# Prefix chunks of a gated delta rule: 16x16 diagonal blocks inverted by row operations on GpSimd, products only for the levels 16, 32 and 64

## The diff under test

The blocks of 16x16 on the diagonal are inverted another way, and the doubling starts at 16: three levels of products are left (16, 32, 64), and GpSimd multiplies with three masks. A (two heads a square) is written to DRAM and its blocks are read back, one block a partition (64 partitions, 256 numbers each; the upper triangles through a copy that transposes). `invert_blocks` does 15 row operations on all blocks at once, each one multiplication and one subtraction that wait for each other, on GpSimd for the chunks 1 to 6 and on VectorE for chunk 0. The inverses and their transposes go to DRAM and come back as 128 partitions by 16x16; eight ACT copies with a scale that is 1 on the block's own partitions and 0 elsewhere place them in D (`expand`). This runs two chunks ahead. `kt`'s scaled copy moves from DVE to ACT (eight copies of one head for two of four heads), kv has four buffers for three and mats three for two, the SSD pieces of the chunks 0 and 1 are done while the first blocks are inverted, and the list of steps is another. The small tiles lie in first_chunk, whose load now waits for the last `expand`.

```diff
-def prefix_phase(nc, tab, con, lean, scratch, sums, S, h, first_kv, first_xb, first_chunk, ps):
-    c, HH, LEVELS = C, HG // 2, 7
-    NL = LEVELS - 1
+def prefix_phase(nc, tab, con, lean, scratch, sums, level_blocks, block_inverses, S, h, first_kv, first_xb, first_chunk, ps):
+
+    c, HH, LEVELS, FIRST_LEVEL = C, HG // 2, 3, 4
+    B = 1 << FIRST_LEVEL
+    NBLK, NQ_ = c // B, 2 * HH * (c // B)
...
-        kv = [first_kv] + [sb(f"f_kv{i}", [P, KT + VT, c]) for i in (1, 2)]
+        kv = [first_kv] + [sb(f"f_kv{i}", [P, KT + VT, c]) for i in (1, 2, 3)]
...
-        mats = [sb(f"f_mats{i}", [P, LEVELS, HH, c]) for i in range(2)]
+        mats = [sb(f"f_mats{i}", [P, LEVELS, HH, c]) for i in range(3)]
+        own_block = sb("f_own_block", [P, NBLK])
+        lent = first_chunk[:, :, :].rearrange("p m n -> p (m n)")
+        small, turned, outer = (lent[:, i * B * B:(i + 1) * B * B].rearrange("p (i j) -> p i j", j=B) for i in range(3))
+        inverse = lent[:, 3 * B * B:5 * B * B].rearrange("p (t i j) -> p t i j", t=2, j=B)
+        compact = lent[:, 5 * B * B:5 * B * B + 4 * HH * B].rearrange("p (q j) -> p q j", j=B)
...
+        def ssd(n):
+
+            return [("bt", n)] + [(kind, n, s) for kind, s in (("ssd", 0), ("ssd", 1), ("acc", 0), ("ssd", 2), ("acc", 1), ("ssd", 3), ("acc", 2), ("acc", 3))]
+
         def steps():
 
-
-            first = [("kt", 0), ("vt", 0), ("dec", 0), ("G", 0)]
-            order = first
-            for n in range(NLEAN):
-                beside = [[] for _ in range(2 * NL)]
-                for s, (at, sum_at) in enumerate(((1, 3), (3, 7), (7, 10), (10, 11))):
-                    beside[at].append(("ssd", n, s))
-                    beside[sum_at].insert(0, ("acc", n, s))
-
-                setup = [("bt", n)] + ([("KS", n - 1)] if n else [])
-                if n:
-                    for at, kind in ((2, "VN"), (4, "SU")):
-                        beside[at].append((kind, n - 1))
-                if n < NLEAN - 1:
-                    for at, kind in ((5, "kt"), (6, "vt"), (8, "dec"), (9, "G")):
-                        beside[at].append((kind, n + 1))
-                order = order + [("begin", n)] + setup
-                for l in range(NL):
-                    order = order + [("X", n, l)] + beside[2 * l] + [("ch", n, l)] + beside[2 * l + 1]
-            return order + [(kind, NLEAN - 1) for kind in ("KS", "VN", "SU")]
+            def level(n, l):
+                return [("X", n, l)], [("ch", n, l)]
+
+            s0, s1 = ssd(0), ssd(1)
+            order = [("kt", 0), ("vt", 0), ("dec", 0), ("G", 0)] + s0[0:3] + [("dec", 1)] + s0[3:5] + [("G", 1)] + s0[5:7] + [("invert", 0), ("kt", 1)] + s0[7:] + [
+                ("vt", 1), ("dec", 2)] + s1[0:4] + [("G", 2)] + s1[4:] + [("expand", 0)]
+            for l in range(LEVELS):
+                order = order + [("X", 0, l), ("ch", 0, l)]
+            order = order + [("expand", 1)]
+            for n in range(1, NLEAN):
+                bt, ssd0, ssd1, acc0, ssd2, acc1, ssd3, acc2, acc3 = ([x] if n > 1 else [] for x in ssd(n))
+                X, ch = ([[(kind, n, l)] for l in range(LEVELS)] for kind in ("X", "ch"))
+                KS, VN, SU = ([(kind, n - 1)] for kind in ("KS", "VN", "SU"))
+                if n == NLEAN - 1:
+                    order = order + X[0] + bt + ssd0 + ch[0] + KS + ssd1 + X[1] + acc0 + VN + ch[1] + SU + ssd2 + X[2] + acc1 + ch[2]
+                    order = order + [("KS", n)] + ssd3 + acc2 + [("VN", n)] + acc3 + [("SU", n)]
+                    continue
+                further = n + 2 < NLEAN
+                dec, G = ([(kind, n + 2)] if further else [] for kind in ("dec", "G"))
+                order = order + X[0] + bt + ssd0 + ch[0] + dec + acc0 + ssd1 + X[1] + G + acc1 + ch[1] + KS + ssd2 + X[2] + acc2 + ssd3
+                order = order + VN + ch[2] + [("expand", n + 1)] + SU + acc3 + [("kt", n + 1), ("vt", n + 1)]
+            return order
...
+        def invert_blocks(eng, step, n, before):
+
+            eng.wait_ge(small_in, 32 * (n + 1))
+            if n:
+                eng.wait_ge(inverse_out, 16 * n)
+            result = inverse[0:NQ_, 0, :, :]
+            flat = result.rearrange("p i j -> p (i j)")
+            eng.tensor_copy(small[NQ_ // 2:NQ_, :, :], turned[NQ_ // 2:NQ_, :, :].rearrange("p i j -> p j i")).then_inc(step, 1)
+            eng.wait_ge(step, before + 1)
+            eng.memset(flat, 0.0).then_inc(step, 1)
+            eng.wait_ge(step, before + 2)
+            eng.memset(flat[:, 0:B * B:B + 1], 1.0).then_inc(step, 1)
+            for k in range(B - 1):
+                rows, cols = B - 1 - k, k + 1
+                shape = [NQ_, rows, cols]
+                product = outer[0:NQ_, 0:rows, 0:cols]
+                eng.wait_ge(step, before + 3 + 2 * k)
+                eng.tensor_tensor(product, small[0:NQ_, k + 1:B, k:k + 1].to_broadcast(shape), result[:, k:k + 1, 0:cols].to_broadcast(shape), ALU.mult).then_inc(step, 1)
+                eng.wait_ge(step, before + 4 + 2 * k)
+                eng.tensor_tensor(result[:, k + 1:B, 0:cols], result[:, k + 1:B, 0:cols], product, ALU.subtract).then_inc(step, 1)
+            eng.wait_ge(step, before + 1 + 2 * B)
+            eng.tensor_copy(inverse[0:NQ_, 1, :, :], result.rearrange("p i j -> p j i")).then_inc(inverted, 1)
...
+            def load_kv(n):
+                if n >= 4:
+                    sp.wait_ge(m_KS, 2 * (n - 3))
+                sp.dma_start(kv[n % 4][:, :, :], scratch[KT0:KT0 + KT + VT, :, n * c:(n + 1) * c].rearrange("m p n -> p m n")).then_inc(kv_in[n % 4], 16)
+
+            def load_sums(n):
                 if n >= 2:
                     sp.wait_ge(m_dec, 2 * (n - 1))
                 sp.dma_start(sel[n % 2][3 * H:3 * H + 3, :, :], sums[:, n * c:(n + 1) * c].rearrange(
                     "(a h) n -> a h n", a=3)[:, HS:H, :]).then_inc(sums_in[n % 2], 16)
+
+            def load_xb(n):
                 if n >= 2:
                     sp.wait_ge(m_xT, 4 * (n - 1))
-                if n == 0:
-                    continue
                 for s in range(4):
                     g, j = divmod(4 * n + s, NLEAN)
                     cols = slice(j * c, (j + 1) * c)
                     sp.dma_start(xb[n % 2][:, s, 0:4, :], scratch[4 * g:4 * g + 4, :, cols].rearrange("m p n -> p m n")).then_inc(xb_in[n % 2], 16)
                     sp.dma_start(xb[n % 2][:, s, 4, :], scratch[BT0 + g, :, cols]).then_inc(xb_in[n % 2], 16)
 
+            def send_blocks(n):
+                sp.wait_ge(v_AT, n + 1)
+                sp.dma_start(level_blocks[n].rearrange("(a r) -> a r", a=HH)[:, 0:c * c].rearrange("a (i j) -> i a j", j=c), AT[:, :, :]).then_inc(AT_out, 16)
+                sp.wait_ge(AT_out, 16 * (n + 1))
+                if n:
+                    sp.wait_ge(inverted, n)
+                own = level_blocks[n].rearrange("(q r) -> q r", q=HH * NBLK)[:, 0:B * c].rearrange("q (i j) -> q i j", j=c)[:, :, 0:B]
+                sp.dma_start(small[0:NQ_ // 2, :, :], own).then_inc(small_in, 16)
+                sp.dma_start(turned[NQ_ // 2:NQ_, :, :], own).then_inc(small_in, 16)
+
+            def bring_inverses(n):
+                sp.wait_ge(inverted, n + 1)
+                sp.dma_start(block_inverses[n].rearrange("t q e -> q t e"), inverse[0:NQ_, :, :, :].rearrange("q t i j -> q t (i j)")).then_inc(inverse_out, 16)
+                sp.wait_ge(inverse_out, 16 * (n + 1))
+                if n:
+                    sp.wait_ge(a_D, n)
+                of = block_inverses[n].rearrange("t q e -> (t q e)")
+                sp.dma_start(compact[:, :, :], bass.AP(tensor=of.tensor, offset=of.offset, ap=[[B, P], [NBLK * B * B, 4 * HH], [1, B]])).then_inc(compact_in, 16)
+
+            load_sums(0)
+            load_kv(1)
+            load_sums(1)
+            load_xb(1)
+            send_blocks(0)
+            load_sums(2)
+            load_kv(2)
+            send_blocks(1)
+            bring_inverses(0)
+            load_kv(3)
+            for n in range(NLEAN):
+                if n and n + 1 < NLEAN:
+                    load_xb(n + 1)
+                if n + 1 < NLEAN:
+                    bring_inverses(n + 1)
+                if n + 2 < NLEAN:
+                    send_blocks(n + 2)
+                if n and n + 3 < NLEAN:
+                    load_kv(n + 3)
+                if n + 3 < NLEAN:
+                    load_sums(n + 3)
             sp.dma_start(con["selT"][3 * H:3 * H + 3, :, 0:CF], sums[:, LP:LP + CF].rearrange("(a h) n -> a h n", a=3)).then_inc(chunk_in, 16)
+            sp.wait_ge(a_D, NLEAN)
             sp.dma_start(first_chunk[:, :, :], scratch[:, :, LP:LP + CF].rearrange("m p n -> p m n")).then_inc(chunk_in, 16)
             sp.wait_ge(chunk_in, 32)
...
-                if kind == "begin":
-                    pe.wait_ge(p_mat, LEVELS * n + 1)
-                    if n:
-                        pe.wait_ge(v_sub, 12 * n)
```

(125 more changed lines are left out.)

65 lines of the change are left out of this document (29 added, 36 removed).

## The program it belongs to

```python
def gdn_segment(q, k, v, g, beta, S0):
    ...
    def step(S, inp):
        qc, kc, vc, gc, bc = inp
        gcum = jnp.cumsum(gc, axis=-1)
        seg = gcum[..., :, None] - gcum[..., None, :]
        decay = jnp.exp(jnp.where(incl, seg, -jnp.inf))
        kb = kc * bc[..., None]
        amat = jnp.where(strict, jnp.einsum('bhik,bhjk->bhij', kb, kc) * decay, 0.0)
        rhs = jnp.concatenate([vc * bc[..., None], kb * jnp.exp(gcum)[..., None]], axis=-1)
        sol = lax.linalg.triangular_solve(eye + amat, rhs, left_side=True, lower=True, unit_diagonal=True)
        u, w = sol[..., :GDN_DV], sol[..., GDN_DV:]
        v_new = u - jnp.einsum('bhik,bhkv->bhiv', w, S)
        ...
        S = S * jnp.exp(last)[..., None, None] + jnp.einsum(
            'bhjk,bhjv->bhkv', kc * jnp.exp(last[..., None] - gcum)[..., None], v_new)
        return S, o
```

## Where the time went without the edit

| what | value |
|---|---|
| time, median of 3 runs (lowest to highest) | 1189.51 us (1186.46 to 1191.82) |
| span of the profiled execution, slowest core | 1155.7 us (all cores: 1142.4 to 1155.7) |
| PE busy | 1061.1 us (92%) |
| DVE busy | 710.9 us (62%) |
| ACT busy | 471.5 us (41%) |
| POOL busy | 322.0 us (28%) |
| mean granted TensorE clock of the cores | 0.961 to 0.973 |
| first and last record of tile f_D (the squares of inverses) | 577.5 us, 820.5 us |

### One profiled run, no edit

One profiled execution on the slowest core, in us unless ns is written; L12 is line 12 of the kernel. 1 busy time (PEld: TensorE's weight loads), 2 busy tenths in 40 slices (PEclk: granted clock), 3 DMA queues, 4 the chain that ended last, 5 costly groups with the idle time before them and its releaser, 6 DMA issues. The chain is left out here.

```text
span 1155.7 us, 22748 instructions; the slowest of 8 cores (1142.4 to 1155.7 us)
## 1 busy us (share of the span) xinstructions
PE 1061.1 (92%) x8550; PEld 1000.5 (87%) x8557; DVE 710.9 (62%) x1579; ACT 471.5 (41%) x1048; POOL 322.0 (28%) x409
## 2 busy tenths in 40 slices
PE   3988899998999999969779999999789898999997
PEld 2988899998999999968768888888668688999997
DVE  4897576673766787647257777777397854134421
ACT  4545354542554645355544434443335431022210
POOL 0134445341345555121042221122051530001100
PEclk9989899998999999999989999999798989999999
DMA  7013434441442432779642321240310036999870
GB/s 232 5 34 93 147 120 126 129 138 37 135 135 77 151 115 93 224 241 344 200 120 83 83 71 33 63 95 2 82 60 20 1 126 230 317 332 341 303 255 20
DMA packets 89509, 156.44 MB, mean 135 GB/s; under 512 B 17986, under 2 KB 53058, under 8 KB 88250
## 3 DMA queue, kind: packets, MB, share of 16 engines
q1 hardware_dynamic: 89402, 154.99, 42.8%
HBM read 130.27 MB, written 24.70 MB: 134 GB/s over the span
## 5 line engine op out<-in xcount | busy, mean ns | idle before, releaser
L565 PE MATMUL c_ps<-h_hi,pwh 128*128 128x262 f32 (+1 forms) x952 | 274.9, 289 | 10.7 <-ACT c_first_w L706 5.0
L565 PE MATMUL c_ps<-h_lo,pwh 128*128 128x262 f32 (+1 forms) x952 | 272.2, 286 | 0.0
L565 PE MATMUL c_ps<-h_hi,pwl 128*128 128x262 f32 (+1 forms) x952 | 272.2, 286 | 0.0
L565 PEld LDWEIGHTS c_ps<-h_hi,pwh 128*128 128x128 f32 x952 | 182.2, 191 | 12.2 <-DVE pwl L870 6.1
L565 PEld LDWEIGHTS c_ps<-h_lo,pwh 128*128 128x128 f32 x952 | 182.6, 192 | 0.0
L565 PEld LDWEIGHTS c_ps<-h_hi,pwl 128*128 128x128 f32 x952 | 182.1, 191 | 0.0
L905 DVE SCALAR_TENSOR_TENSOR p_flat<-p_flat,p_cw 128x1047 f32<-128x1047 f32 x102 | 138.9, 1363 | 0.1
L1931 POOL TENSOR_TENSOR f_mats<-f_AT,c_levels 128x512 f32<-128x512 f32 x49 | 60.3, 1265 | 150.3 <-DVE f_AT L1875 150.3
L870 DVE TENSOR_TENSOR pwl<-pw,pwh 128x512 fp32r<-128x512 f32 x68 | 64.0, 942 | 55.2 <-ACT pwh L694 54.8
L1907 DVE TENSOR_TENSOR f_D<-f_D,c_ps 128x128 f32<-128x128 f32 (+1 forms) x336 | 69.6, 270 | 38.7 <-PE c_ps L1758 38.3
L706 ACT ACTIVATE p_flat<-c_ps 128x262 f32<-128x262 f32 x96 | 35.8, 385 | 83.6 <-PE c_ps L565 83.6
(11 more groups left out here) (498 smaller groups left out, 2354.5 us busy)
## 6 DMA issues: line engine op xcount, KB each, us to landing
projected<-c_O SPq DMA_DIRECT2D x36, 522.0 KB, 4.7
pw<-in_w_in SPq DMA_DIRECT2D x72, 256.0 KB, 3.9
c_first_w<-in_w_own SPq DMA_DIRECT2D x21, 512.0 KB, 6.2
o_w<-in_w_own SPq DMA_DIRECT2D x21, 512.0 KB, 9.9
c_xb<-projected SPq DMA_DIRECT2D x17, 256.0 KB, 4.2
f_kv<-projected SPq DMA_DIRECT2D x4, 1024.0 KB, 6.9
t_w<-in_w_up SPq DMA_DIRECT2D x8, 512.0 KB, 13.8
o_kl<-projected SPq DMA_DIRECT2D x2, 1792.0 KB, 13.8
```

The costliest lines, as they stand in the source:

```text
L565: ins = pe.matmul(out, l[s % RING][:, k, :], r[b][:, j, k, :], start=(begins and k == 0 and a == 0), stop=(k == HK - 1 and a == 2), skip_g ...
```

## Timing with the edit

Faster: a run takes 2.8% less time than it did.

The kernel went from 1189.46 us to 1156.19 us (medians of 4 runs each): 0.9717 of the time before, 95% interval 0.9690 to 0.9744, 33 us faster. In a later comparison it went from 1157.15 to 1127.73 us, 0.9738 (0.9714 to 0.9762). In that one the medians hold one execution of each kernel in the chip's slower state, in which the cores of a die run at a lower clock and take some 5 to 8% longer; without them the medians are 1157.0 and 1126.6 us, 30 us apart.

What follows compares the result with a forecast made beforehand. The prediction took the GpSimd and DRAM loop (22 to 28 us) as limit, 25 us a chunk: six chunks save 47 us, the start costs perhaps 10 plus 5, the last chunk shortens; net about 40, so 1150 us, range 1126 to 1178.

Steps and rivals of the forecast that it cites:

- PE sets the pace of a chunk, and 80 of 258 passes go: Prefix chunks: PE, busy 31.9 of 32.8 us, sets the pace; dropping three levels saves about 10 us, leaving PE about 23.
- The loop of inversion and DRAM trips: Prefix chunks: GpSimd inversion of 16 us plus three DRAM trips of 6 to 12 us, so 25 us a chunk.
- Six chunks save 8 us each, 47 us: Prefix phase: six chunks each get about 8 us shorter, 47 us together.
- the start costs 10 to 15: Start of the prefix phase: chunk 0's inversion and trips expose perhaps 10 us, the first GpSimd inverse perhaps 5 more.
- The wait for the first GpSimd inverse: Start of the prefix phase: waiting for GpSimd's first inverse costs perhaps 5 us.
- The way to slower: Prefix chunks: GpSimd's small operations cost far more beside busy DVE, 50 us a chunk, kernel about 1290 us; slower 0.09.
- the rival: The way to slower, its price taken from GpSimd's copies of 3 columns at 1.21 us in the projection; slower 0.09.

## Afterwards

### Why the prediction was right, and which of its steps missed

The prediction was a gain of about 40 us; measured were 33 us in the first comparison and 30 us in the second, in which the kernel before takes 1157 us.

The main cause: three of six levels of products fall out of each chunk. With the three levels put back as work (the products of the first level done four times over) and all the rest of the change kept, the kernel took 1197.3 us, 1.035 of the kernel before, for 0.974 with them away: the levels are worth some 70 us, and everything else in the change together costs some 38 us of it back. The period of a chunk shows it: 33.2 us before, 26.4 after, 36.3 with the levels back; PE records 260, 188 and 260.

**PE sets the pace of a chunk, and 80 of 258 passes go.** Right in the mechanism; the count is 76, as the first transposition has 4 passes and not 8 (the whole trace has 8019 PE records for 8550, 531 fewer; seven times 76 are 532). A chunk's window has 188 records, a few of them at an edge and counted in both windows that meet there, and PE is busy for 23.8 of its 26.4 us; 23 us of work for PE alone was forecast. The other 2.5 us are short waits of PE for copies of ACT and a product of DVE (in the chunk of 704.8 to 731.2 us 1.2 us for f_kw, 0.7 for f_bt, 0.6 for f_wx).

**The loop of inversion and DRAM trips, 22 to 28 us, becomes the limit, so a chunk takes 25 us.** The size was right and the role was wrong. A round takes 23 us: 12.7 us of inversion (16 forecast, from 0.27 us and 1.95 ns a column, which makes 0.39 us of 63 columns where 0.30 were measured) and some 10 us of trips (6 to 12 forecast). But it is shorter than the chunk and hidden: with 1 row operation for 15 on GpSimd the phase took 227.1 us for 228.0 and the kernel was not faster (1129.1 us for 1127.7), and in the changed kernel the queue that sends A to DRAM waited for it, with the trip before done, for 5.2 and 5.5 us in the last two rounds. It is not hidden by much. With each multiplication of the inversion done three times, the inversion took 23.1 us and the round 33.4 us, the kernel took 1179.4 us, 1.019 of before, and the gain was gone. That the forecast of 25 us came near 26.4 was luck: the limit it was taken from is not the one that holds.

**Six chunks save 8 us each, 47 us, and the start costs 10 to 15.** A chunk saves 6.8 us (33.2 to 26.4), and the start costs more than forecast. Two errors of the stretches below cancel for the most part, and that the sum comes near 40 us is partly luck. Put together from core 2's two traces:

| stretch | before, us | after, us | change |
|---|---|---|---|
| first A to the first product of chunk 0 | 5.3 | 38.0 | +32.7 |
| first product of chunk 0 to that of chunk 6 | 198.0 | 138.3 | -59.7 |
| from there to the next phase's first scan_mat | 59.9 | 51.7 | -8.2 |
| sum | 263.2 | 228.0 | -35.2 |

The chunks 0 and 1 now have no SSD work beside them (chunk 0's three levels take 13.7 us, bare), because that work was moved into the start; that makes the second row larger than six times 6.8 us and the first row larger by the same work. What was mis-sized for itself is the start: PE was busy for 23.6 of its 38.6 us, at a mean granted clock of 0.82, between the two levels (1.2 and 2.4 GHz), where the chunks have 1.00. After the longest of PE's waits, 8.5 us, a pass that took 0.38 us before it takes 0.61. 7.7 us of the start are DVE's inversion of chunk 0, which ran from 594.0 to 604.0 us and stood in DVE's list ahead of a copy that PE waited 8.5 us for: with 1 of its 15 row operations the phase was 7.7 us shorter and the kernel took 1119.7 us, 0.968 of before. That DVE's list would hold PE was not in the prediction. The wait for the first GpSimd inverse, 5 us in the prediction, did not come: ACT never waits for an inverse in the changed kernel, and PE waits 2.1 and 2.6 us for the ACT copies that place the first two.

**The way to slower: GpSimd's small operations at over a microsecond beside a busy DVE, as its copies of 3 columns in the projection.** It did not come, but its mechanism is in the trace, in four of the six inversions, once in each. Timeline of the kernel after, DVE and POOL together:

```profile
703.18 1.22 DVE L1958 TENSOR_TENSOR c_S<-c_S,t_EL 128x1024 f32<-128x1024 f32 x1
703.29 1.19 POOL L1668 TENSOR_TENSOR c_chunk<-c_chunk 64x28 f32<-64x28 f32 x1
704.56 0.25 POOL L1670 TENSOR_TENSOR c_chunk<-c_chunk 64x28 f32<-64x28 f32 x1
...
708.54 0.30 POOL L1668 TENSOR_TENSOR c_chunk<-c_chunk 64x64 f32<-64x64 f32 x1
```

28 columns take 1.19 us where they start beside DVE's product of the state, whose two inputs both lie in SBUF, and end when that ends; a moment later 28 columns take 0.25 us. Beside DVE's instructions that read PSUM (those that write f_D, f_vb, f_wx, with c_ps as an input) they keep their 0.2 to 0.3 us, and in a chunk of the prefix phase those are 48 of DVE's 50. The copies of 3 columns that the rival took its price from are the same case: in the kernel before, one that starts at 196.17 us takes 1.28 us beside a DVE instruction on p_flat and p_cw, both in SBUF, that runs from 196.10 for 1.30 us, and the shortest takes 0.18 us. So "a busy DVE" was too wide a condition. The Trainium skill, "SBUF — State Buffer", section "Who interferes with whom", says that a DVE instruction with two SBUF inputs contends with a GpSimd instruction that reads SBUF, and one with at most one such input, outside the 2-port perf modes, does not; the trace agrees, with 1.19 us against 0.25.

**What the spans hid.** The traces at the time of the result had spans of 1155.7 and 1153.0 us. In the last stage, whose code the change leaves alone, the first trace of the changed kernel had a granted clock of 0.81, between the two levels, and 221 passes in 30 us, and the trace of before 1.00. Run again in a later comparison, the changed kernel had 1.00 there, 264 passes in 30 us, and 1127.7 us against 1157.2 of the kernel before; from the next phase's first scan_mat to the end it took 305.7 us, for 306.4 before the change and 332.9 in the first trace. So the change does not slow the last stage. All four executions of the changed kernel in the first comparison had mean clocks of 0.912 to 0.936, those behind the later 1126.6 us 0.950 to 0.965, and they took 30 us more; the kernel before took 32 us more in the first comparison than in the later one, but its clocks in those executions are not on record. Why they were held at 0.81 no run here shows. The Trainium skill, "TensorE: Matmul & The Clock Gate", section "Seeing it yourself", describes a peak-current limit that takes a die to 13/16 of its clock, 0.8125, when three or more of its cores run dense matmuls; the 0.81 of the first trace is that number, on all eight cores, but in the later execution all eight cores ran the same stage at 1.00, so it does not follow from the load alone, and the measurement decides.

Left open: what of the 3 us that a chunk with six levels takes more in the new arrangement (36.3 for 33.2) is the order of the list, kt's copy on ACT or the wider products; no run separates them. The trace with six levels shows PE waiting 1.2 us a chunk for ACT's f_kw and 0.7 for its f_bt, waits that the kernel before does not have.

### What to carry to other kernels

Work moved to an idle engine and through DRAM was hidden here as long as its whole round, operations and trips together, stayed under the period of what it feeds: 23 us under 26.4, while a round of 33.4 us ate the gain of 30 us and 22 more. What was paid all the same is the first round, which had little to hide under, and the wait of PE behind the engine on whose ordered list that round was placed. Before reading a difference from two spans, compare the granted clock of a stretch that the change doesn't touch.

### What the runs showed of the hardware

- Groups of POOL by form in the kernel after, core 6 (behind the first bar: busy us, mean ns). Small tensor_tensor operations on GpSimd cost far less than a microsecond, and little more for four times the columns:

```profile
L1668 POOL TENSOR_TENSOR c_chunk<-c_chunk 64x63 f32<-64x63 f32 x12 | 3.6, 297 | 0.9
...
L1668 POOL TENSOR_TENSOR c_chunk<-c_chunk 64x15 f32<-64x15 f32 x12 | 2.5, 212 | 1.0
```

  15 columns 212 ns, 63 columns 297 ns, and some 80 ns from the end of one to the start of the next that waits for it. DVE did the same operations in 170 to 220 ns with about 30 ns between, but for two of 15 columns beside GpSimd's products with the masks, which took 0.50 and 1.07 us. The inversion took 10.0 us on DVE and 12.7 on GpSimd, a ratio of 1.3, where a product or sum of 128x512 with both inputs in SBUF takes 0.69 us on DVE (f_AT) and 1.16 on GpSimd (f_mats), 1.7.
- Transfers of 128 to 256 KB to and from DRAM cost 2.3 to 3.6 us each from issue to landing (A out, 256 KB, 2.3; inverses out, 128 KB, 2.4; inverses in, 128 KB, 3.6; medians of the changed kernel, core 6); the loads of f_kv, 1 MB each, took 5.8.
